# A transformer block with 32 experts: residual by identity products, norm factors in the router's weights

**Profile.** How to read it: one execution, slowest core, us unless ns; L and a number is a source line. 1 busy time by engine, 2 the same in 40 slices (tenths; PEclk the granted TensorE clock), 3 DMA queues, 4 the chain that set the end, 5 groups by cost and what they waited for, 6 DMA issues and landing times.

```text
span 1289.6 us, 13140 instructions
## 1 busy us (share of the span) xinstructions
PE 1222.6 (95%) x5186; PEld 511.5 (40%) x5186; DVE 244.7 (19%) x622; ACT 218.6 (17%) x380; POOL 4.4 (0%) x13
## 2 busy tenths in 40 slices
PE   6999999999999999999999999999999999999996
PEld 4764565544533333333333333333333333333332
DVE  0237333211131111111111111111111111111112
ACT  2230232200221111111111111111111111111101
POOL 0000000000000000000000000000000000000000
PEclk9999999999989999999999999999999999999999
DMA  9753314443779999999999999999999999999993
GB/s 320 267 196 130 131 66 163 140 158 136 301 303 418 429 428 431 428 431 427 432 427 430 431 430 430 430 430 430 429 428 431 429 431 428 431 428 431 429 429 148
DMA packets 64971, 452.89 MB, mean 351 GB/s; under 512 B 8848, under 2 KB 16400, under 8 KB 34992
## 3 DMA queue, kind: packets, MB, share of 16 engines
q1 hardware_dynamic: 62112, 448.32, 83.9%
q10 hardware_dynamic: 2768, 4.06, 0.9%
q0 software_dynamic: 64, 0.13, 0.0%
HBM read 451.44 MB, written 1.05 MB: 351 GB/s over the span
## 4 chain that ended last, share of the span: by engine, by line
PE 67%; DMA 27%; SPq 4%; DVE 1%; issue 1%; ACT 0%; ACTq 0%; DVEq 0%
PE bank L1002 21%; PE bank L746 16%; PE bank L1031 12%; DMA rot_a<-in_b_gate_up 10%; DMA att<-in_b_gate_up 8%; DMA roped<-in_b_gate_up 8%; PE bank L734 7%; PE bank L964 2%; SPq L452 2%; PE bank L936 2%; PE bank L955 2%; PE bank L728 1%; PE bank L947 1%; SPq L447 1%; DMA ring<-in_w_in 1%; PE bank L1021 1%
## 5 line engine op out<-in xcount | busy, mean ns | idle before, releaser
L1002 PE MATMUL bank<-ring,att 128*64 128x512 f32 x1376 | 302.8, 592 | 0.0
L1002 PEld LDWEIGHTS bank<-ring,att 128*64 128x64 f32 x1376 | 98.6, 137 | 197.1 <-issue 194.5
L1031 PE MATMUL bank<-ring,roped 128*64 128x512 f32 x688 | 154.7, 597 | 1.0 <-ACT roped L694 1.0
L746 PE MATMUL bank<-ring,hT_m 128*128 128x512 f32 (+2 forms) x384 | 149.6, 544 | 3.7 <-DMA ring<-in_w_in 3.7
L1391 DVE TENSOR_SCALAR att<-bank 128x512 f32<-128x512 f32 x32 | 22.1, 691 | 661.5 <-PE bank L1002 661.5
L746 PEld LDWEIGHTS bank<-ring,hT_m 128*128 128x128 f32 x384 | 72.1, 192 | 67.0 <-issue 57.4
L690 ACT ACTIVATE roped<-att 128x512 f32<-128x512 f32 x32 | 20.2, 630 | 404.9 <-DVE att L1391 404.9
L1031 PEld LDWEIGHTS bank<-ring,roped 128*64 128x64 f32 x688 | 47.8, 138 | 90.8 <-issue 87.6
L1002 PE MATMUL bank<-mem_kv,att 128*64 128x512 f32 x336 | 75.7, 592 | 0.0
L955 PE MATMUL bank<-rot_b,mem_qr 64*128 64x512 f32 x264 | 66.3, 615 | 2.5 <-issue 1.8
L936 PE MATMUL bank<-mem_v,mem_qr 128*64 128x512 f32 x256 | 62.2, 607 | 0.1
(11 more groups left out here) (194 smaller groups left out, 937.0 us busy)
## 6 DMA issues: line engine op xcount, KB each, us to landing
ring<-in_w_gate_up SPq DMA_DIRECT2D x86, 2048.0 KB, 32.6
ring<-in_w_down SPq DMA_DIRECT2D x43, 2048.0 KB, 35.8
mem_kv<-in_w_gate_up SPq DMA_DIRECT2D x21, 2048.0 KB, 35.0
ring<-in_w_in SPq DMA_DIRECT2D x10, 2048.0 KB, 7.9
mem_q<-in_w_down SPq DMA_DIRECT2D x11, 1024.0 KB, 32.1
mem_qn<-in_w_down SPq DMA_DIRECT2D x11, 1024.0 KB, 35.9
hT_m<-in_w_gate_up SPq DMA_DIRECT2D x11, 1024.0 KB, 28.6
mem_k<-in_w_gate_up SPq DMA_DIRECT2D x11, 1024.0 KB, 32.0
```

The lines of the kernel that those rows point to most:

```text
L746: last = nc.tensor.matmul(o[:, 0:width], a[:, k, tok(t)], w[:, k, :], start=(k == 0), stop=(k == KD - 1))
L1002: ins = nc.tensor.matmul((BG, BL)[n // 2][SLOTS * (n % 2):SLOTS * (n % 2 + 1), :], lhs, w[k][:, n * COLS:(n + 1) * COLS], start=False, sto ...
L1031: ins = nc.tensor.matmul(BY[SLOTS * n:SLOTS * (n + 1), :], ACT_T[:, k, SLOTS * h:SLOTS * (h + 1)], w[k // 2][:, a:a + COLS], start=(h == 0 ...
```

**Old kernel.**

| what | us |
|---|---|
| median of three runs (1291.22 to 1295.35) | 1293.2 |
| the profiled execution, its own time | 1291.46 |
| span of its profile | 1289.6 |
| TensorE busy in the span | 1222.6 |
| last router product ends (logits) | 355.4 |
| first weight product of expert 0 starts | 365.6 |
| first sum of the end (VectorE, L1429) starts | 1279.96 |

**Computes.**

```python
def rms_norm(x, g):
    xf = x.astype(jnp.float32)
    y = xf * lax.rsqrt(jnp.mean(xf * xf, axis=-1, keepdims=True) + NORM_EPS)
    return (y * g.astype(jnp.float32)).astype(x.dtype)
...
        merged = g[:, :, 0, :] * y_a + g[:, :, 1, :] * y_b
        x = x + merged @ w_out[l]
        hn = rms_norm(x, norm_ffn_g[l])
        x = x + moe_ffn(hn, w_router[l], b_router[l], w_gate_up[l], b_gate_up[l],
                        w_down[l], b_down[l])
    return rms_norm(x, norm_final_g)
...
    logits = (xt @ w_router + b_router).astype(jnp.float32)
    top_vals, top_idx = lax.top_k(logits, MOE_TOP_K)
    gates = jax.nn.softmax(top_vals, axis=-1)
```

**Modification.** X is no longer added at the end: four products of the identity with X start the accumulation in banks 0 to 3 (`residual`), two ahead of the ranking, one ahead of the first gather, one ahead of expert 0. The gain of the norm is multiplied into the router's weights, so TensorE transposes X itself instead of HN; one transposed half (nT10) is made in the middle of the product xo11. The norm's factor is computed for each token tile by itself, with the square root's table loaded ahead. At the end the squares and the products with the gain read the banks directly, and the last scaling is done by GpSimd (tile 0), ScalarE and VectorE (halves of tile 1), with three stores instead of two.

```diff
-            for t in range(T):
-                sp.wait_ge(out_ready, t + 1)
-                sp.dma_start(out_v[:, t, :], X[:, t, :]).then_inc(stored, 16)
-            sp.wait_ge(stored, 16 * T)
+            for n, (t, a, b) in enumerate(((0, 0, D_MODEL), (1, 0, COLS), (1, COLS, D_MODEL))):
+                sp.wait_ge(out_ready[n], 1)
+                sp.dma_start(out_v[:, t, a:b], X[:, t, a:b]).then_inc(stored, 16)
+            sp.wait_ge(stored, 16 * 3)
...
+            pool.wait_ge(rstd_ready, 5)
+            pool.wait_ge(out_gained, 2)
+            nc.gpsimd.tensor_scalar(X[:, 0, :], X[:, 0, :], rstd[:, N_OUT:N_OUT + 1], None, ALU.mult)\
+                .then_inc(out_ready[0], 1)
...
-            def square(dst, src, junk):
+            def square(dst, src, junk, scale=1.0):
 
                 if n_squares[0]:
                     act.wait_ge(squares, n_squares[0])
-                nc.scalar.activation(junk, src, ACT.Square, accum_out=dst).then_inc(squares, 1)
+                nc.scalar.activation(junk, src, ACT.Square, scale=scale, accum_out=dst).then_inc(squares, 1)
...
+            nc.scalar.activation(root[:, N_OUT:N_OUT + 1], const("ones")[:, 0:1], ACT.Sqrt)
+            for t in range(T):
+                if t:
+                    evacuate("nT10", HT[:, 0:4, tok(1)], blocks("nT10"))
                 for c in range(2):
                     wait_sb(act, f"xo{c}{t}")
                 square(ssq[:, N_FFN + t:N_FFN + t + 1], X[:, t, :], junk)
-                for q in range(2):
+                for q in range(t, 2):
                     evacuate(f"nT{t}{q}", HT[:, 4 * q:4 * q + 4, tok(t)], blocks(f"nT{t}{q}"))
-            roots_of(3, N_FFN, N_FFN + T)
-            act.wait_ge(rstd_ready, 3)
-            for t in range(T):
+                roots_of(3 + t, N_FFN + t, N_FFN + t + 1)
+                act.wait_ge(rstd_ready, 3 + t)
+                act.wait_ge(hf_ready, 2 * t + 2)
                 nc.scalar.activation(HN[:, t, :], HN[:, t, :], ACT.Identity,
                                      scale=rstd[:, N_FFN + t:N_FFN + t + 1]).then_inc(hn_ready, 1)
             act.wait_ge(b_down_in, 32)
...
+            def square_of_bank(b):
+                act.wait_ge(acc_done, b + 1)
+                square(ssq[:, N_OUT + b:N_OUT + b + 1], bank[b][:, :], junk[:, 0:COLS], D_MODEL ** -0.5)
+
+            for b in range(3):
+                square_of_bank(b)
+            roots_of(5, N_OUT, N_OUT + 1)
+            square_of_bank(3)
+            roots_of(6, N_OUT + 1, N_OUT + 2)
+            act.wait_ge(rstd_ready, 6)
+            act.wait_ge(out_gained, 4)
+            nc.scalar.activation(X[:, 1, 0:COLS], X[:, 1, 0:COLS], ACT.Identity,
+                                 scale=rstd[:, N_OUT + 1:N_OUT + 2]).then_inc(out_ready[1], 1)
...
-                        pe.wait_ge(hf_ready, 2)
-                        turned("nT", HN, 0)
-                    one("xo", f"wo{c}", c, t, HT, k_waits={0: "mT00", 4: "mT01"} if (t, c) == (0, 0) else {})
+                        wait_sb(pe, "xo00")
+                        wait_sb(pe, "xo10")
+                        turned("nT", X, 0)
+                    if (t, c) == (1, 1):
+                        one("xo", "wo1", 1, 1, HT, ks=range(0, 4))
+                        wait_sb(pe, "xo01")
+                        turned("nT", X, 1, [0])
+                        one("xo", "wo1", 1, 1, HT, ks=range(4, 8))
+                    else:
+                        one("xo", f"wo{c}", c, t, HT, k_waits={0: "mT00", 4: "mT01"} if (t, c) == (0, 0) else {})
 
             turned_in("nT", 0)
-            pe.wait_ge(router_in, 32)
+            pe.wait_ge(router_scaled, 1)
             o = claim("logits")
-            for t in range(T):
-                for k in range(KD):
-                    if (t, k) == (0, 4):
-                        pe.wait_ge(hf_ready, 2 * T)
-                        turned("nT", HN, 1)
-                    elif (t, k) == (1, 0):
-                        turned_in("nT", 1)
+
+            def logits(t, ks):
+
+                for k in ks:
                     last = nc.tensor.matmul(o[:, t * N_EXPERTS:(t + 1) * N_EXPERTS], HT[:, k, tok(t)], w_rt[:, k, :],
                                             start=(k == 0), stop=(k == KD - 1))
-            last.then_inc(full("logits"), 1)
-
+                return last
+
+            logits(0, range(0, 4))
+            wait_sb(pe, "xo11")
+            turned("nT", X, 1, [1])
+            logits(0, range(4, 8))
+            wait_sb(pe, "nT10")
+            logits(1, range(0, 4))
+            wait_sb(pe, "nT11")
+            logits(1, range(4, 8)).then_inc(full("logits"), 1)
+
+            def residual(t, h):
+
+                b = 2 * t + h
+                pe.wait_ge(psum_emptied[b], USES[b])
+                nc.tensor.matmul(bank[b][:, :], ident, X[:, t, h * COLS:(h + 1) * COLS], start=True, stop=False)
+
+            residual(0, 0)
+            residual(0, 1)
...
+            residual(1, 0)
             wait_sb(pe, "logits")
             pe.wait_ge(hn_ready, T)
             gather(0)
             pe.wait_ge(gates_in, 1)
             gates_turned(claim("gT")).then_inc(full("gT"), 1)
             turn_rows(0)
+            residual(1, 1)
...
+            dve.wait_ge(gain_f_in, 16)
+            dve.wait_ge(router_in, 32)
+            nc.vector.tensor_tensor(w_rt, w_rt, gain_f[:, :].unsqueeze(2).to_broadcast([P, KD, N_EXPERTS]), ALU.mult)\
+                .then_inc(router_scaled, 1)
             dve.wait_ge(gain_in, 32)
             for t in range(T):
                 for c in range(2):
@@ -1257,11 +1305,10 @@
                     dve.wait_ge(*freed_at(n))
                     nc.vector.tensor_tensor(HN[:, t, cols], X[:, t, cols], gain_ffn[:, cols], ALU.mult)\
                         .then_inc(hf_ready, 1)
-            norm_scale(3, 4 * T, (N_FFN, N_FFN + T, D_MODEL))
-
-
-
-            dve.wait_ge(router_in, 32)
+                norm_scale(3 + t, 3 * T + t + 1, (N_FFN + t, N_FFN + t + 1, D_MODEL))
...
+            def times_gain(b):
+
+                t, cols = b // 2, slice((b % 2) * COLS, (b % 2 + 1) * COLS)
+                dve.wait_ge(squares, 4 * T + b + 1)
+                nc.vector.tensor_tensor(X[:, t, cols], bank[b][:, :], gain_out[:, cols], ALU.mult).then_inc(out_gained, 1)
+
+            def mean_of(t):
+
+                a = N_OUT + 2 * t
+                dve.wait_ge(squares, 4 * T + 2 * t + 2)
+                nc.vector.tensor_scalar(msq[:, N_OUT + t:N_OUT + t + 1], ssq[:, a:a + 1], ssq[:, a + 1:a + 2], NORM_EPS,
+                                        ALU.add, ALU.add).then_inc(means, 1)
+
+            def inverse_root(t):
+
+                dve.wait_ge(roots, 5 + t)
+                nc.vector.reciprocal(rstd[:, N_OUT + t:N_OUT + t + 1], root[:, N_OUT + t:N_OUT + t + 1])\
+                    .then_inc(rstd_ready, 1)
+                dve.wait_ge(rstd_ready, 5 + t)
+
+            def scaled(t, cols, n):
+
+                nc.vector.tensor_scalar(X[:, t, cols], X[:, t, cols], rstd[:, N_OUT + t:N_OUT + t + 1], None, ALU.mult)\
+                    .then_inc(out_ready[n], 1)
+
             dve.wait_ge(out_gain_in, 16)
-            for t in range(T):
-                norm_scale(4 + t, 4 * T + t + 1, (N_OUT + t, N_OUT + t + 1, D_MODEL))
-                nc.vector.scalar_tensor_tensor(X[:, t, :], X[:, t, :], rstd[:, N_OUT + t:N_OUT + t + 1], gain_out,
-                                               ALU.mult, ALU.mult).then_inc(out_ready, 1)
+            times_gain(0)
+            mean_of(0)
+            times_gain(1)
+            times_gain(2)
+            mean_of(1)
+            inverse_root(0)
+            times_gain(3)
+            dve.wait_ge(out_gained, 4)
+            inverse_root(1)
+            scaled(1, slice(COLS, D_MODEL), 2)
```

More of the change, by code:

```diff
@@ L64, in hybrid_block_kernel @@
 def hybrid_block_kernel(nc, x, norm_attn_g, w_in, q_lora_g, kv_lora_g, w_uq, w_uk, w_uv, w_o_mla, w_o_dsa,
-                        b_gate, w_out, norm_ffn_g, w_router, b_router, w_gate_up, b_gate_up, w_down,
+                        b_gate, w_out, norm_ffn_g, ffn_gain_turned, w_router, b_router, w_gate_up, b_gate_up, w_down,
                         b_down, norm_final_g, consts, out):
@@ L140, in hybrid_block_kernel @@
     tiles += [f"{n}{c}{t}" for n in ("ya", "yb") for c in range(2) for t in range(T)][:-1]
-    tiles += ["mT00", "yb11", "mT01", "xo00", "mT10", "mT11", "xo10", "xo01", "nT00", "nT01", "xo11"]
-    tiles += ["logits", "nT10", "nT11", "rank", "count", "gT"]
+    tiles += ["mT00", "yb11", "mT01", "xo00", "mT10", "mT11", "xo10", "xo01", "nT00", "nT01", "xo11", "nT10"]
+    tiles += ["logits", "nT11", "rank", "count", "gT"]
     NBANK = 8
-    ROUTING = {"logits": 7, "nT10": 4, "nT11": 5, "rank": 5, "count": 4, "gT": 5}
+    ROUTING = {"nT10": 4, "xo11": 6, "logits": 7, "nT11": 5, "rank": 5, "count": 4, "gT": 5}
     TILE, USES = {}, [0] * NBANK
@@ L180, in hybrid_block_kernel @@
         wi = sb("wi", T * IDX_HEADS)
```

(35 more changed lines are left out.)

**Predicted.** The prediction took the DMA queues to bound the expert loop, so expert 0's start sets the end. 1293.2 + 1.1 (later expert 0) - 0.5 (ending) gave 1293.8; a third of up to 3 us for the clock made it 1292.8 us, range 1289.2 to 1296.2.

**Effect.** The edit hardly moved the run time (-0.21%).

The changed kernel took 1291.1 us (median of 20 runs, 1289.88 to 1298.31) against 1294.76 us for the kernel before (20 runs, 1291.22 to 1296.53). The ratio is 0.9979 with a 95% interval of 0.9969 to 0.9988, that is 2.7 us less (1.6 to 4.0). The ratios here are estimated from all executions of both kernels and are not the quotient of the two medians. The profiled execution took 1290.36 us with a span of 1288.5 us.

The account below looks back on a forecast made before the run.

Parts of the forecast that it names:

- The DMA queues set the pace of the loop, so a shift of expert 0 arrives at the end: Expert loop: DMA share 1.01 from 370 us; whatever moves expert 0's start (365.6 us) moves the end by as much.
- The logits come 1.1 us earlier: Router's stage: transposes skip VectorE's 0.69 us gain product, copies and router products move forward; logits 1.1 us earlier.
- Two identity products fit in the wait, two stand in the path at 1.8 to 2.6 us: Router's stage: first two fit TensorE's 1.68 us wait for VectorE; third and fourth, before gather and expert 0, cost 1.8-2.6 us.
- That the clock holds was put at a third, worth up to 3 us: Ranking and gather: a busier TensorE holds a higher clock, worth up to 3 us, weighed at a third.
- expert 0 had been forecast to start 0.7 to 1.5 us later: Router's stage: net of earlier logits and added identity products, expert 0 starts 0.7 to 1.5 us later.
- The ending saves 0.5 us: End of kernel: squares and gain products from the banks, and scaling split over three engines, save 0.5 us net.
- The last scaling was to end 1.0 us earlier: End of kernel: the last scaling, split over three engines, ends perhaps 1.0 us earlier.
- Storing everything at once was to take back 0.5 us: End of kernel: storing the whole 1 MB output at once, not in two staggered halves, takes back about half the scaling's gain.
- the 1293.2 us of three executions before: Whole kernel: 1293.2 us is the starting time to which the prediction added 1.1 us and subtracted 0.5 us.
- the clock's third: Ranking and gather: the up to 3 us from a higher TensorE clock, counted at a third, lowering 1293.8 to 1292.8 us.

**Why the prediction held its range, and where its steps missed.**

The measured gain has one main cause: TensorE's clock is kept at full speed in the router's stage, between the transposes of the residual (nT0) and the first product of expert 0. At the end, a pause of TensorE that is gone and an ending that is slower, each near 2 us, cancel. Two profiles with the new order of work in the router's stage took 22.05 and 22.04 us for it at a granted clock of 1.00, while four with the old order, in each of which the clock fell to 0.50, took 23.49, 24.64, 24.64 and 23.49 us; means 22.0 and 24.1, 2.0 us apart, of the 2.7 us (1.6 to 4.0) measured. With the identity products taken out of that stage, and everything else as changed, the granted clock fell to 0.50 again, the stage took 23.11 us, and the kernel took 0.9994 of the time of before (0.9985 to 1.0002) instead of 0.9979 (0.9969 to 0.9988). So of the 2.0 us, 1.1 us are what the products gain by holding the clock, less what they cost; 0.4 us (23.49 to 23.11 us) are the shorter chain ahead of the ranking; the rest is that in two of the four profiles with the old order the clock fell sooner, within the router's products.

The Trainium skill, in "TensorE: Matmul & The Clock Gate", Part 1, names two states of the clock gate, 1.2 and 2.4 GHz, and says that it is set by how busy the engine has recently been; the traces agree in the two levels, with 0.50 and 1.00 and the gather of the same eight instructions at 3.68 and 1.94 us.

All executions together point the same way. Their mean granted clock was 0.981 to 0.990, median 0.9865, over 20 of the changed kernel, and 0.979 to 0.996, median 0.983, over 35 of the kernel before; a fall to 0.50 for the 6.8 us of the first profile is worth 0.0026 of it (an estimate, half of 6.8 of 1290 us). Falls in other stages enter this mean too, so it supports the reading and does not show it.

Point by point:

- *The DMA queues set the pace of the loop, so a shift of expert 0 arrives at the end.* The share is 1.01 before and after, and the stretch from expert 0 to the last scatter was 911.11 and 911.38 us before, 910.91 us after. In the two profiles of the kernel before, expert 0 started 1.9 us apart and the last scatter 2.1 us apart. So this holds for the change. Over all eight profiles the stretch was 910.7 to 913.8 us, a spread as large as the gains in question, and a part of it has a cause: in three of them, none of the change or of the kernel before, the clock fell once more behind a wait of 2.3 us for the last expert's biases, and from there to the last scatter it took 36.8 to 37.2 us instead of 35.7 us.
- *The logits come 1.1 us earlier.* They came 0.3 us earlier (13.3 us after nT0 started before, 13.0 us after). Between the end of xo11 and the last router product 1.3 us were saved, from 5.4 to 4.0 us, but xo11 ended 1.0 us later: 0.5 us for the row of transposes in its middle, and 0.5 us that the prediction overlooked. xo11 was moved from bank 0 to bank 6, which holds the transposed block nT00, and starts only when ScalarE has copied that out (0.34 us idle, ended by ScalarE's copy): 1.38 us after nT0 instead of 0.87 us.
- *Two identity products fit in the wait, two stand in the path at 1.8 to 2.6 us.* The first two fit. The other two took 1.10 and 1.02 us, but cost about 1.3 us together, so this term was too high. The third stands where TensorE would have waited for VectorE's one-hot matrix: the gather started 1.48 us after the counting, and 1.10 us in a profile at the same clock without that product, 0.4 us less. Between the start of the row transposes and that of the bias product ahead of expert 0, the fourth made 1.54 us out of 0.68 us, 0.9 us more.
- *That the clock holds was put at a third, worth up to 3 us.* This is the step that missed, in its weight. It held in both profiles with the new order, and between logits and expert 0 it gave 0.6 us up to the gather (2.43 us from ranking to gather before; at full clock, without the third product, 0.69 + 1.10 = 1.79 us, an estimate) and 1.7 us in the gather, 2.4 us together. Less the 1.3 us above, that stretch shrank from 10.2 to 9.1 us, where expert 0 had been forecast to start 0.7 to 1.5 us later. The products pay for themselves by keeping the engine at work.
- *The ending saves 0.5 us.* In itself it costs 1.7 us: 12.42, 12.46 and 12.49 us in three kernels with it, and 10.49, 10.81 and 10.86 us in three kernels with the old one and no pause, from the first product of the last scatter to the end of the span. Both terms missed. The last scaling was to end 1.0 us earlier; it ended 8.1 us into that stretch, against 7.5 to 7.8 us with the old ending, since GpSimd's scaling of one tile took 2.85 us, against 0.61 us for VectorE's half tile. Storing everything at once was to take back 0.5 us; the three stores left together, 4.35 us from the last scaling to the end of the span, where it was 3.0 us with two staggered stores, 1.3 us more. The Trainium skill, in "GPSIMD Engine Reference", 4.1 Engine selection, calls GpSimd about line-rate for operations with one input; here, next to 2 x 0.61 us of VectorE, it took 2.3 times as long.
- *What the prediction did not see: the pause.* In both profiles of the kernel before, TensorE stops between the first and the second product of its last scatter, 2.5 and 1.9 us from the start of one to the start of the next, where all eight instructions took 1.99 us together in the other kernels. The row was there to be read. With only the residual's products added in an expert and the additions turned into copies, the pause was gone and the kernel took 0.9983 of the time. In the change the pause is gone too, and that pays for the slower ending: 12.42 us against 12.88 and 12.34 us.

The sum: 2.0 us from the router's stage and 0.2 us from the end, 2.2 us, lies in the interval of the measured 2.7 us. The forecast, 1292.8 us, or 0.4 us less than the 1293.2 us of three executions before, held its range (1291.1 us against 1294.76 us of twenty executions) in part by luck: the two errors at the end, a pause that vanished and an ending that is slower, each near 2 us, cancelled, and the router's stage, forecast 0.1 us longer with the clock's third counted in and 2.0 us shorter in the profiles, was an error of 2.1 us within a range of more than 3 us either way.

What stays open: with two filler products between logits and ranking, and nothing else, the kernel took 0.9970 (0.9958 to 0.9982) of the time of before. The lost pause explains about 1.8 us of its 3.9 us. In its one profile the clock had already fallen in the logits, and the router's stage was no faster than before. That execution was the second longest of twelve: four of them took 1287.2 to 1287.6 us at a mean granted clock of 0.988 to 0.992, the other eight 1289.7 to 1293.1 us at 0.983 to 0.987. This fits a clock that held in those four, but none of them was profiled. The change with the old ending should have been 1.7 us faster than the change and was not clearly so (0.9980 against 0.9979). Its profile lost 2.9 us between expert 0 and the last scatter: 1.5 us by the clock's fall ahead of the last expert, 1.4 us unexplained. No run here tells whether that is its program or chance.

**What to carry to other kernels.**

Work that must be done somewhere on TensorE is best put where the engine waits for another, and its worth is read from the clock after the wait as well as from the wait itself: 1.7 us idle cost 2.4 us behind it here, and two products on the path took back 1.3 us of that. Before an ending is judged, its rows are searched for "issue" gaps, since a pause that any edit removes is credited to the edit; a second edit that only shifts the instructions tells the two apart. One profile per kernel is one draw: a stretch that is long in it is first compared, stage by stage, with the other profiles. A share given to a third engine helps only if that engine ends with the others and the stores don't wait for it in order.

**What the runs showed of the hardware.**

- From the start of one product to the start of the next TensorE took 2.5 and 1.9 us (1.81 and 1.21 us idle), with no wait that the profile shows, in both profiles of one program, just behind the jump over the extra expert rounds that are not needed, and in none of the six profiles of programs whose instructions lie elsewhere. The cause was not tested. The Trainium skill, in "Runtime: NRT & Kernel Launch", Instruction fetch mechanics, says that instructions are fetched in blocks ahead of use and that a taken branch out of the fetched window stalls the engine; that fits the place, and no run here shows the fetch.
- The same wait pattern let the clock fall at different times: in two profiles with the old order it fell while TensorE waited for VectorE (at 356 us), in three others sooner, within the logits (between 354 and 356 us), behind a wait of 0.70 us. In the two of these three that had no added products it cost 1.15 us more (24.64 against 23.49 us).
- A wait of the same length did not always let the clock fall: six profiles have 2.3 us of waiting for the last expert's biases; in three the granted clock was then 0.66, 0.72 and 0.78 from 1240 to 1245 us, and in three it stayed at 1.00. From the bias product to the last scatter the first took 36.8 to 37.2 us, the others 35.7 us.
